# Decoder layer on eight cores: own-row slabs placed behind whole units instead of behind each half of a unit

## What was changed

The loop that lists the middle units (ten of them, twenty halves) filled own-row slabs in behind each half, about five at a time. Now it does so only behind the second half of each unit, about ten at a time. The number of slabs, their contents and the places before and behind this loop are the same. All orders that follow from the plan are worked out anew.

```diff
     fill(FIRST_FILL)
     for i, unit in enumerate(units):
         slabs.append(unit)
-        fill(FIRST_FILL + (early - FIRST_FILL) * (i + 1) // len(units))
+        if i % 2:
+            fill(FIRST_FILL + (early - FIRST_FILL) * (i + 1) // len(units))
     slabs += [("unit", last + u, s) for s in range(2) for u in range(JOINT)]
```

## The computation

```python
h = rms_norm(x, norm_g[l])
proj = jnp.einsum('bsd,de->bse', h, w_in[l])
q, k, v, g_attn, xr, g_lru, m_attn, m_lru = jnp.split(proj, split_points, axis=-1)
q = rms_norm(q.reshape(B, S, ATTN_HEADS, HEAD_DIM), q_norm_g[l])
k = rms_norm(k.reshape(B, S, ATTN_HEADS, HEAD_DIM), k_norm_g[l])
ya = moba_attention(q, k, v).reshape(B, S, ATTN_WIDTH) * jax.nn.silu(g_attn)
xr = causal_depthwise_conv(xr, conv_w[l], conv_b[l])
yb = rg_lru(xr, lru_wr[l], lru_br[l], lru_wi[l], lru_bi[l], lru_lambda[l]) * jax.nn.silu(g_lru)
ua = jnp.einsum('bse,ed->bsd', ya, w_up_attn[l])
ub = jnp.einsum('bse,ed->bsd', yb, w_up_lru[l])
merged = jax.nn.sigmoid(m_attn) * ua + jax.nn.sigmoid(m_lru) * ub
x = x + jnp.einsum('bsd,de->bse', merged, w_out[l])
pg = jax.nn.sigmoid(jnp.einsum('bsd,de->bse', rms_norm(x, ple_norm_g[l]), w_ple_gate[l]) + b_ple_gate[l])
x = x + jnp.einsum('bsk,kd->bsd', p[l], w_ple[l]) * pg
```

## Baseline

| | |
|---|---|
| time, median of 3 runs | 513.64 us (513.09 to 517.53) |
| the profiled execution: its time, its span on the slowest core | 513.81 us, 512.2 us |
| spans of the eight cores | 499.7 to 512.2 us |
| TensorE busy | 470.7 us (92%) |
| VectorE busy, ScalarE busy | 189.9 us (37%), 179.8 us (35%) |
| read from HBM | 147.18 MB, mean 289 GB/s with the writes |
| chain that ended last | PE 59%, DMA 17%, SPq 7%, DVE 7%, ACT 5% |
| VectorE idle time is the releaser of the unit matmuls (L783) | 14.5 us |

### One profiled run, no edit

How to read it: one execution, slowest core, us unless ns; L and a number is a source line. 1 busy time by engine, 2 the same in 40 slices (tenths; PEclk the granted TensorE clock), 3 DMA queues, 4 the chain that set the end, 5 groups by cost and what they waited for, 6 DMA issues and landing times.

```text
span 512.2 us, 6607 instructions; the slowest of 8 cores (499.7 to 512.2 us)
## 1 busy us (share of the span) xinstructions
PE 470.7 (92%) x2205; PEld 270.5 (53%) x2205; DVE 189.9 (37%) x214; ACT 179.8 (35%) x224; POOL 54.4 (11%) x81
## 2 busy tenths in 40 slices
PE   0989999898997999997999999999999999999674
PEld 0867555454554665554555658643888863333110
DVE  2985656566836343217113412465101011011011
ACT  4863266637555517124114221382332110001000
POOL 2336222301321201000000000000000000000000
PEclk9999999899999899999899999999999999999998
DMA  7999798699769698999999893979999489999994
GB/s 207 312 274 323 213 329 293 202 302 300 217 219 319 216 298 270 302 335 340 318 323 362 271 349 126 395 194 337 322 310 376 169 260 315 330 341 321 322 376 178
DMA packets 41951, 148.12 MB, mean 289 GB/s; under 512 B 4800, under 2 KB 5952, under 8 KB 41920
## 3 DMA queue, kind: packets, MB, share of 16 engines
q1 hardware_dynamic: 41056, 146.93, 87.3%
q10 hardware_dynamic: 864, 0.79, 0.6%
HBM read 147.18 MB, written 0.52 MB: 288 GB/s over the span
## 4 chain that ended last, share of the span: by engine, by line
PE 59%; DMA 17%; SPq 7%; DVE 7%; ACT 5%; issue 5%; POOL 0%; DVEq 0%; ACTq 0%; POOLq 0%
PE bank L793 20%; PE bank L783 8%; DMA lru_stages<-w_slabs 8%; DMA stage<-w_slabs 8%; PE bank L784 7%; PE bank L785 7%; SPq L680 7%; PE bank L805 3%; PE bank L818 3%; PE bank L806 3%; PE bank L807 3%; DVE w_hl L1100 1%; DMA late_stages<-x_rows 1%; PE bank L833 1%; ACT w_hl L961 1%
## 5 line engine op out<-in xcount | busy, mean ns | idle before, releaser
L783 PE MATMUL bank<-act,w_hl 128*128 128x512 f32 x256 | 104.7, 409 | 14.5 <-DVE w_hl L1100 14.5
L784 PE MATMUL bank<-act,w_hl 128*128 128x512 f32 x256 | 101.6, 397 | 0.0
L785 PE MATMUL bank<-act,w_hl 128*128 128x512 f32 x256 | 101.2, 395 | 0.0
L793 PE MATMUL bank<-stage,x_own 128*64 128x512 f32 x404 | 95.6, 614 | 0.0
L783 PEld LDWEIGHTS bank<-act,w_hl 128*128 128x128 f32 x256 | 49.1, 192 | 43.1 <-issue 33.4
L793 PEld LDWEIGHTS bank<-stage,x_own 128*64 128x64 f32 x404 | 27.6, 140 | 53.9 <-issue 53.9
L785 PEld LDWEIGHTS bank<-act,w_hl 128*128 128x128 f32 x256 | 49.1, 192 | 10.9
L784 PEld LDWEIGHTS bank<-act,w_hl 128*128 128x128 f32 x256 | 49.1, 192 | 9.8 <-issue 0.2
L1100 DVE TENSOR_TENSOR w_hl<-stage,w_hl 128x1024 fp32r<-128x1024 f32 x25 | 34.3, 1374 | 53.3 <-ACT w_hl L961 53.3
L961 ACT CAST w_hl<-stage 128x1024 fp32r<-128x1024 f32 x25 | 26.1, 1043 | 48.1 <-DMA stage<-w_slabs 32.7
L1100 DVE TENSOR_TENSOR w_hl<-lru_stages,w_hl 128x1024 fp32r<-128x1024 f32 x10 | 12.2, 1224 | 51.9 <-ACT w_hl L961 51.9
(11 more groups left out here) (206 smaller groups left out, 541.3 us busy)
## 6 DMA issues: line engine op xcount, KB each, us to landing
stage<-w_slabs SPq DMA_DIRECT2D x167, 512.0 KB, 9.4
lru_stages<-w_slabs SPq DMA_DIRECT2D x38, 512.0 KB, 11.1
late_stages<-w_slabs SPq DMA_DIRECT2D x22, 512.0 KB, 16.9
ring_stages<-w_slabs SPq DMA_DIRECT2D x12, 512.0 KB, 16.8
stage<-xT SPq DMA_DIRECT2D x8, 512.0 KB, 13.7
probs_stages<-w_slabs SPq DMA_DIRECT2D x8, 512.0 KB, 13.5
late_stages<-x_rows SPq DMA_DIRECT2D x4, 512.0 KB, 8.8
soft_stages<-w_slabs SPq DMA_DIRECT2D x4, 512.0 KB, 19.7
```

Of the source, the lines that this page charges most:

```text
L783: pe.matmul(dst, hi, act[:, k, 0, :], start=k == 0, stop=False)
L784: pe.matmul(dst, hi, act[:, k, 1, :], start=False, stop=False)
L785: mm = pe.matmul(dst, lo, act[:, k, 0, :], start=False, stop=k == KC - 1)
L793: mm = pe.matmul(dst[a * OWN:(a + 1) * OWN, :], own, slab[:, a * SEQ:(a + 1) * SEQ], start=k == 0, stop=last)
```

## On the chip

The kernel needs nearly the same time, 0.46% less.

The changed kernel takes 511.14 us (median of 20 runs) against 513.15 us (median of 20 runs). The ratio is 0.9954, with a 95% interval of 0.9937 to 0.9971: 2.4 us less (0.0046 x 513.15), clear of noise and under 1%. The ratio leaves out disturbed executions.

The account below looks back on a forecast made before the run. TensorE was taken as almost gapless where the change acts, the DMA engines as full from 420 to 470 us. 513.6 - 2 + about 0.5 = 512 us, 8 in 10 between 503 and 522.

Parts of the forecast that it names:

- 2 us saved in changeovers: TensorE between unit matmuls and own-row slabs: ten of twenty runs go, 10 x 0.2 = 2 us of its time.
- half a microsecond lost to thinner buffers: Slab buffers in the middle units: larger swing and late halves behind a run eat about 0.5 us of the 2 us.
- The size of a changeover: Edges of an own-row run on TensorE: 0.32 and 0.33 us against about 0.23 us, so 0.2 us each run.
- The arithmetic of the stock: Landed slabs during a run of ten: stock falls by 4.4, not 2.2; twelve stage slots can just carry it.
- the way to the other side: Stock dry at ends of five long runs, 1.6 us each, clock falls: about 522 us; slower by over 1% 0.27.
- How much reaches the end: After the middle units: DMA is full from 420 to 470 us, so TensorE's gain counts only through slots freed earlier.

## Review

### Why the prediction was right, and where its steps were off

Forecast were 512 us, within 1%, from 2 us saved in changeovers and half a microsecond lost to thinner buffers. Measured were 511.14 us, a ratio of 0.9954 (0.9937 to 0.9971), or 2.4 us less. The time and the direction came out. The mechanism of the saving was right and its size too small (3.5 us in place of 2 us), and what was lost again was more than the 0.5 us forecast (about 1.1 us) and was not lost to the stock of slabs. The two misses partly cancel, so that the sum came within 1 us of the time is in part luck.

**The main cause.** TensorE has ten changeovers less between the matmuls of a unit (128 x 128 weights) and those of an own-row slab (128 x 64 weights, two halves of the array's output side by side). Each costs 0.35 us in the traces: a run of k own-row slabs takes 0.35 us + 0.858 us x k, in the kernel before and after alike, and ten of them are 3.5 us. The work of the mean core from the first own-row slab (near 52 us) to the next stage (near 345 us) fell by as much, from 285.0 to 281.6 us. In the profiled executions 0.7 us of it came back (1.0 us more waits, 0.3 us less at the low clock), and the mean core ended 2.4 us earlier; but one execution's mean end scatters by 1 to 2 us, so only the work is firm in this account. With sixteen more such runs put into the changed kernel, and its loads, slots and other orders untouched, the work was 6.1 us more and the ratio to the kernel before 1.0001 (0.9978 to 1.0024): the gain was gone. That each run has this cost is shown. That the whole 2.4 us at the end is owed to it is not: see the last point.

**The size of a changeover was forecast too small.** The prediction took 0.2 us, from the two unit matmuls at the edges of a run that hold their place for 0.32 and 0.33 us where others take 0.23 us. That leaves out what is lost inside the run. It shows when runs of different length are set side by side: five slabs take 4.64 us and ten take 8.94 us, 0.34 us less than twice five. The Trainium skill, "TensorEngine Tiling (Array Packing)", section "Key Properties", states that changing the tiling mode, and not just the tile, drains TensorE. By that rule each run has two drains, one in and one out. The traces agree: the cost belongs to a run and not to its length, with 0.35 us for the pair, and it goes with the shape of the weights. Four float32 transposes of 128 x 128 blocks set among own-row slabs, with the number format the same on both sides, cost 0.30 us beside their own time (median of 252 places), and set among unit matmuls, with the format changed and the shape kept, 0.03 us (median of 32 places). That what happens in those 0.3 us is a drain, no run here shows.

**What was lost again was not lost to the stock.** The prediction gave back 0.5 us because the stock of landed slabs swings more. With runs of ten this did not happen at all: between 50 and 340 us no matmul waits for a DMA or for a split, on any core. The waits that there are, 9.3 us before and 10.3 us after on the mean core, are for VectorE and ScalarE: on the slowest core the turn of `probs` rose from 2.7 to 4.4 us and that of `tok` from 0.6 to 3.8 us, while the gates of the heads fell from 7.2 to 3.0 us. Their places in TensorE's order moved when the order was worked out anew. The 1.0 us by which these waits grew would cover the 1.1 us lost, but it is within the scatter of single executions, so that it went there is likely and not shown. From the next stage to the end the mean core took 156.8 us before and 157.2 us after; there the DMA engines are full (share 1.00 from 420 to 470 us) in both kernels.

**The arithmetic of the stock was right about its limit.** The estimate was that ten in a row take 4.4 slabs from a stock of at most twelve. Runs of twenty take twice that, and with them TensorE waits for slabs and for splits of slabs that landed late (2.4 and 5.8 us on the slowest core), the DMA share from 180 to 240 us falls to 0.82 (0.98 with runs of ten), the low clock costs the mean core 5.5 us (1.9 us with runs of ten), and the ratio is 1.0186 (1.0148 to 1.0224). A turn that waits 5.8 us on that core stands behind the split of a late slab too. This is the loss that the prediction named as the way to the other side. Where between ten and twenty it begins was not measured.

**How much reaches the end was left open, and can't be put into one number.** A microsecond of TensorE in this stretch has no fixed price. 9.1 us of matmuls taken out of the changed kernel left the ratio where it was (0.9955 against 0.9954, on two chips), as the waits grew from 10.3 to 17.8 us. 9.1 us added gave 0.999 (0.996 to 1.002) beside 0.9983 (0.9946 to 1.0021) for the changed kernel on the same chip, as the waits shrank from 9.2 to 5.6 us; the mean core ended some 2 us later (505.3 against 503.2 us, standard errors 0.3 and 0.7). At that price the 3.4 us of work would be worth less than 1 us. And long runs with the loads of the kernel before had 2.9 us less work and 3.4 us more waits than short runs with the new loads on the same chip, and no gain in the time (0.9996, 0.9965 to 1.0027), though their mean core ended some 2 us earlier than that of the kernel before there (506.4 against 508.3 us, standard errors 0.6 and 0.2). The chains of the heads (convolution and gates, scores and `probs`) hold TensorE at a few places, and a saving counts only if the order lets it through. How much of the 2.4 us is the lower number of runs and how much a luckier place of the waits stays open: a difference of 1 us between two orders is at the edge of what these runs resolve.

### What to carry to other kernels

When two shapes of matmul alternate, fit the time of a run against its length and don't read the changeover off its edges: here a run cost 0.35 us beside its slabs, nearly twice what the edges showed. The cost went with the shape of the weights and hardly with the number format. Grouping pays while the stock of loaded slabs carries the longer run, ten slabs with twelve slots here, and is a loss of 1.9% at twenty. And before paying for work saved on a busy engine, look at the waits that it has left in that stretch: with 9 to 10 us of them, removing 9.1 us of matmuls bought nothing that could be measured.

### What was not expected of the hardware

Own-row slabs cost TensorE 0.858 us each whether five or eleven stand in a row, and the changeover is the same 0.35 us for one slab alone (1.22 us) as for eleven (9.79 us). Also, with 40 matmuls more the low clock all but vanished from the stretch (0.2 us against 1.9 us on the mean core, one execution each), while TensorE's idle times fell from 9.2 to 5.6 us. The mean granted clock bears this out over all executions that the ratio counts: 0.996 with 40 matmuls more and 0.992 in the changed kernel on the same chip, against 0.983 with 40 less on another chip. So a part of the added 9.1 us paid for itself.
